# Four of the prompt tile's expert groups move from layer 0's expert stage into layer 1's input projection, summed on VectorE, with the prompt tile projected in a second pass

**Trace summary.** How to read it: one execution, slowest core, us unless ns; L and a number is a source line. 1 busy time by engine, 2 the same in 40 slices (tenths; PEclk the granted TensorE clock), 3 DMA queues, 4 the chain that set the end, 5 groups by cost and what they waited for, 6 DMA issues and landing times. The chain is left out here.

```text
span 4643.1 us, 47713 instructions
## 1 busy us (share of the span) xinstructions
PE 3702.2 (80%) x12086; PEld 1822.9 (39%) x12086; DVE 2973.8 (64%) x7241; ACT 741.8 (16%) x2082; POOL 2487.4 (54%) x2600
## 2 busy tenths in 40 slices
PE   6987858778878887888779777687878878888887
PEld 3456433334333433343234453333333334333332
DVE  3745676666766666777720356776766676676776
ACT  0011111111111111112100340111111111111111
POOL 0000047777767776777700100676777677777775
PEclk8988979999999999999989788899999999999999
DMA  6721269999999999999931003899999999999998
GB/s 244 264 87 18 77 247 409 404 403 394 405 400 403 390 404 398 388 409 408 405 108 47 24 0 107 333 408 400 405 388 405 400 391 403 398 407 386 409 404 348
DMA packets 445089, 1477.36 MB, mean 318 GB/s; under 512 B 48612, under 2 KB 69988, under 8 KB 444548
## 3 DMA queue, kind: packets, MB, share of 16 engines
q0 software_dynamic: 368640, 1342.34, 73.2%
q1 hardware_dynamic: 72004, 123.46, 7.9%
q10 hardware_dynamic: 4160, 8.39, 0.5%
HBM read 1469.20 MB, written 4.82 MB: 317 GB/s over the span
## 5 line engine op out<-in xcount | busy, mean ns | idle before, releaser
L1818 DVE SCALAR_TENSOR_TENSOR big<-big,ps 128x1024 f32<-128x1024 f32 x1280 | 1559.8, 1219 | 940.3 <-DMA big<-in_peer_u,qk 930.0
L1673 POOL DMA_INDIRECT big<-in_peer_u,qk x1264 | 1206.1, 954 | 394.8 <-issue 293.0
L1571 PE MATMUL ps<-big,y 128*128 128x512 f32 x1280 | 665.1, 673 | 343.0 <-ACT y L1632 258.0
L1680 POOL DMA_INDIRECT big<-in_peer_v,qk x632 | 597.2, 945 | 351.8 <-issue 157.2
L1571 PE MATMUL ps<-mod,diag 128*128 128x512 f32 x1248 | 610.9, 615 | 166.4 <-DMA mod<-in_peer_v,qk 166.4
L1571 PE MATMUL ps<-big,diag 128*128 128x512 f32 x1248 | 613.1, 620 | 157.3 <-DMA big<-in_peer_v,qk 156.5
L1680 POOL DMA_INDIRECT mod<-in_peer_v,qk x632 | 613.9, 971 | 198.3 <-issue 175.5
L1571 PE MATMUL ps<-mod,y 128*128 128x512 f32 x1280 | 569.9, 595 | 15.4 <-DMA mod<-in_peer_v,qk 15.4
L1571 PEld LDWEIGHTS ps<-big,y 128*128 128x128 f32 x1280 | 263.8, 214 | 743.1 <-issue 409.7
L1571 PEld LDWEIGHTS ps<-mod,diag 128*128 128x128 f32 x1248 | 215.0, 190 | 562.3 <-issue 470.5
L1571 PEld LDWEIGHTS ps<-big,diag 128*128 128x128 f32 x1248 | 216.8, 191 | 499.4 <-issue 421.0
(11 more groups left out here) (354 smaller groups left out, 3776.9 us busy)
## 6 DMA issues: line engine op xcount, KB each, us to landing
big<-in_peer_u,qk POOLq DMA_INDIRECT x1280, 9.1
mod<-modulation_rows SPq DMA_DIRECT2D x24, 512.0 KB, 10.7
wrk<-in_gla_w_in SPq DMA_DIRECT2D x6, 2048.0 KB, 8.0
lnw<-in_ada_w SPq DMA_DIRECT2D x14, 768.0 KB, 6.0
big<-in_peer_v,qk POOLq DMA_INDIRECT x648, 8.8
mod<-in_ada_w SPq DMA_DIRECT2D x40, 256.0 KB, 3.2
mod<-in_peer_v,qk POOLq DMA_INDIRECT x632, 9.5
qk<-in_ada_w SPq DMA_DIRECT2D x13, 768.0 KB
```

Of the source, the lines that this page charges most:

```text
L1571: mm = pe.matmul(m.ps[:, b + h, :], diag[r], ring_v[r % RV][:, h * HALF:(h + 1) * HALF], start=r == 0 and q % 2 == 0, stop=r == on_pe(n, q ...
L1673: pool.indirect_dma_start(ring_u[r % RU], None, u, bass.IndirectOffsetOnAxis(ap=expert[q % TURN][:, r:r + 1], axis=0)) \
L1680: pool.indirect_dma_start(ring_v[r % RV], None, v, bass.IndirectOffsetOnAxis(ap=expert[q % TURN][:, r:r + 1], axis=0)) \
L1818: dve.scalar_tensor_tensor(out=ring_u[r % RU], in0=ring_u[r % RU], scalar=1.0, in1=xm_ps, op0=ALU.mult, op1=ALU.mult, accum_out=act_u[q % ...
```

**Timings so far.**

| | before |
|---|---|
| median of 3 runs | 4643.23 us (4640.96 to 4643.24) |
| the profiled execution | 4644.88 us, span 4643.1 us |
| busy share of the span: TensorE, VectorE, ScalarE, GpSimd | 80%, 64%, 16%, 54% |
| software DMA queue (the gathers) | 1342.34 MB, 73.2% of the 16 engines' span |
| granted TensorE clock, mean | 0.933 |

**Reference program.**

```python
# D_MODEL = 1024; 128 prompt tokens + 512 latents = 5 tiles of 128 tokens; float32
# every sub-layer: x <- LayerNorm(alpha * x + gate * sublayer(x * (1 + scale) + shift))
def block(xt):                                   # one tile of 128 tokens
    qh = _f32(xt @ w_q).reshape(PEER_TBLOCK, PEER_HEADS, 2, PEER_HALF)
    s = jnp.einsum('thpd,hpnd->thpn', qh, _f32(subkeys))
    v_top, i_top = lax.top_k(s, PEER_TOPK)       # 8 heads, 16 of 128 per half
    ...
    sc, pos = lax.top_k(cand, PEER_TOPK)         # 16 experts of 16384 per head and token
    eidx = jnp.take_along_axis(cidx, pos, axis=-1).reshape(PEER_TBLOCK, PEER_HEADS * PEER_TOPK)
    gate = jax.nn.softmax(sc, axis=-1).reshape(PEER_TBLOCK, PEER_HEADS * PEER_TOPK)
    act = jax.nn.gelu(_f32(jnp.einsum('td,ted->te', xt, u_tab[eidx])))
    return jnp.einsum('te,ted->td', (gate * act).astype(xt.dtype), v_tab[eidx])
```

**Patch.**

`peer` of layer 0 leaves out the sums of heads 4 to 7 of tile 0, but still finds their experts, in periods that then route two groups. `project` is replaced by `project_beside`: there those four groups are gathered, in rings of four row buffers each, and both the `u` products and the `v` sums run on VectorE, while TensorE projects tiles 1 to 4. Then tile 0's sum is gated, added and normalised, and TensorE projects tile 0 in a second pass that loads all weight blocks again. Beyond that: the loops of `peer` are unrolled in both layers, the first query weights and the sub-keys are loaded in the output stage of the mixer, only three tiles are prepared ahead of the first routing, the first eight `v` gathers are issued ahead of the second group's, the four sum banks alternate by pair of groups instead of by tile, and buffers move. The middle of the diff is left out where it only renames.

```diff
-            sp.wait_ge(next_in, 64)
+            w_q = a["peer_w_q"][layer].rearrange("(k p) n -> p k n", p=P)
+            for e in range(2):
+                sp.dma_start(query_weights(m)[e], w_q[:, :, e * 2 * P:(e + 1) * 2 * P]).then_inc(next_in, 16)
+            sp.dma_start(sub_keys(m), a["subkeysT"][layer]).then_inc(next_in, 16)
+            sp.wait_ge(next_in, 112)
...
+DEFERRED = [(h, 0) for h in range(EH // 2, EH)]
+SLOTS_OWN = 6
+
+
+def row_of(buf, i):
+    return buf[:, i * D:(i + 1) * D]
+
+
+def query_weights(m):
+    return [m.big[:, 3 * e * D:(3 * e + 2) * D].rearrange("p (k n) -> p k n", k=KD) for e in range(2)]
+
+
+def sub_keys(m):
+    return m.big[:, 6 * D:8 * D].rearrange("p (g n) -> p g n", g=EH)
+
+
+def expert_slot(m, j):
+    return m.qk[:, j * TOPK:(j + 1) * TOPK].bitcast(U32)
+
+
+def gate_slot(m, j):
+    return m.route_gate[:, j * TOPK:(j + 1) * TOPK]
...
+    deferred = DEFERRED if layer == 0 else []
+    segments = [[(h + e, t) for t in range(NT) for e in range(2) if (h + e, t) not in deferred]
+                for h in range(0, EH, 2)]
+    work = [g for segment in segments for g in segment]
+    N = len(work)
+    first_of = [work.index(segment[0]) for segment in segments]
+    extra_at = {}
+    for j, g in enumerate(deferred):
+        extra_at[first_of[g[0] // 2] + 1 + 3 * (j % 2)] = g
+    routes, period_routes = list(work[0:2]), []
+    for i in range(N):
+        now = work[i + 2:i + 3] + ([extra_at[i]] if i in extra_at else [])
+        period_routes.append([routes.index(g) if g in routes else len(routes) + now.index(g) for g in now])
+        routes += now
+    route_of = [routes.index(g) for g in work]
+    slot_at = {g: SLOTS_OWN + j for j, g in enumerate(deferred)}
+    slot_at.update({g: i % SLOTS_OWN for i, g in enumerate(work)})
+    turn_of = lambda R: routes[R][0] // 2
+    last_use = {(turn_of(R), routes[R][0] % 2): R for R in range(len(routes))}
+
...
-    sum_bank = lambda q: 6 * (tile(q) % 2)
...
+    sum_bank = lambda i: 6 * (i // 2 % 2)
...
-            def sum_v(n, q, r):
-                G, b = n * TURN + q, sum_bank(q)
-                pair_ = pairs_at(n, q)
-                if r == 0 and q % 2 == 0:
-                    pe.wait_ge(summed, pair_ + NT - (1 if tile(q) else 0))
-                pe.wait_ge(landed_v[r % RV], (G * 2 + r // RV + 1) * 16)
-                pe.wait_ge(diagonals, G * TOPK + r + 1)
+            def sum_v(i, r):
+                b = sum_bank(i)
+                if r == 0 and i % 2 == 0 and i >= 4:
+                    pe.wait_ge(summed, NT + i // 2 - 1)
...
+            routed(0)
             for r in range(TOPK):
-                if r < RU:
-                    pool.sem_inc(gather_passed, 1)
-                    pool.indirect_dma_start(ring_u[r], None, u,
-                                            bass.IndirectOffsetOnAxis(ap=expert[0][:, r:r + 1], axis=0)) \
-                        .then_inc(landed_u[r], 16)
-                else:
-                    row_u(0, 0, r)
-            pool.wait_ge(prep.sem, prep.at(NT - 1, "shifted"))
...
+                row_u(0, r)
+            for r in range(RV):
+                row_v(0, r)
+            routed(1)
+            for r in range(RU):
+                row_u(1, r)
+            for r in range(HALF_ROWS, TOPK):
+                row_v(0, r)
+                row_u(1, r)
+            for i in range(1, N - 1):
+                routed(i + 1)
                 for r in range(TOPK):
...
-            with pool.Fori(0, TURNS - 1) as n:
-                for q in range(TURN):
-                    group(n, q, True)
-            for q in range(TURN - 1):
-                group(TURNS - 1, q, True)
-            last_group(TURN - 1)
...
+            for t in range(3):
                 prepare(t)
             for k in range(14):
-                route_piece(0, 0, k)
+                route_piece(0, k)
             for r in range(TOPK):
-                dot(0, 0, r)
-                route_piece(1, 1, r)
-                if r % 3 == 0 and r < 3 * NT:
-                    t = r // 3
+                dot(0, r)
+                if r < 14:
+                    route_piece(1, r)
+                if r in (0, 2):
+                    prepare(3 + r // 2)
+                if r >= 4 and r % 2 == 0 and r < 4 + 2 * NT:
+                    t = (r - 4) // 2
                     dve.wait_ge(prep.sem, prep.at(t, "scaled"))
                     dve.tensor_scalar(m.X[:, t, :], m.X[:, t, :], ALPHA, None, ALU.mult).then_inc(summed, 1)
             dve.wait_ge(rows_in, 16 * 4)
-            period(0, 0, True, True, False)
...
+            for i in range(N):
+                period(i)
...
+def project_beside(nc, m, a):
...
+    layer, RING_ = 1, 4
+    N = len(DEFERRED)
...
+    tiles = [1, 2, 3, 4, 0]
+    blocks = [(g, tiles[0:4]) for g in range(NG)] + [(g, tiles[4:]) for g in range(NG)]
+    units = [(n, g, t) for n, (g, ts) in enumerate(blocks) for t in ts]
+    done_with = [sum(len(ts) for _, ts in blocks[0:n + 1]) for n in range(len(blocks))]
+
+    ring_u = [m.lnw[:, 0], m.lnw[:, 1], row_of(m.big, 0), row_of(m.big, 1)]
+    ring_v = [row_of(m.big, 2), row_of(m.wrk, 8), row_of(m.big, 15), m.qk[:, D:2 * D]]
+    ln_rows = m.lnw
...
+        @block.sync
+        def _(sp):
+            for c in (1, 0):
+                for n in (1, 0):
+                    row = a["rows"][layer, c, n * D:(n + 1) * D]
+                    sp.dma_start(m.mod[:, n, c, :], row.partition_broadcast(P)).then_inc(rows_in[c], 16)
+            for n, (g, ts) in enumerate(blocks):
+                if n >= 2:
+                    sp.wait_ge(ps_full, done_with[n - 2])
+                sp.dma_start(m.W[:, n % 2], w[:, :, g * HALF:(g + 1) * HALF]).then_inc(w_full[n % 2], 16)
+                if n == 1:
+                    sp.dma_start(wg, w[:, :, NP_:NP_ + G]).then_inc(wg_full, 16)
+                if n == NG - 1:
+                    sp.wait_ge(used_u, N * TOPK)
+                    for e, name in enumerate(("g", "b")):
+                        sp.dma_start(ln_rows[:, e, :], a[f"ln_ffn_{name}"][0].partition_broadcast(P)).then_inc(ln_in, 16)
...
+            for r in range(TOPK):
+                row_u(0, r)
+            for j in range(1, N + 1):
+                if j < N:
+                    for r in range(RING_):
+                        row_u(j, r)
+                for r in range(TOPK):
+                    row_v(j - 1, r)
+                    if j < N and r + RING_ < TOPK:
+                        row_u(j, r + RING_)
...
+            def dot(j, r):
+                dve.wait_ge(landed_u[r % RING_], (j * (TOPK // RING_) + r // RING_ + 1) * 16)
+                dve.scalar_tensor_tensor(out=ring_u[r % RING_], in0=ring_u[r % RING_], scalar=1.0, in1=xm, op0=ALU.mult,
+                                         op1=ALU.mult, accum_out=act_u[j % 2][:, r:r + 1]).then_inc(used_u, 1)
...
+            def weights(j):
+                b = j % 2
+                dve.wait_ge(gelu_act.sem, gelu_act.at(j, "tanh"))
+                dve.scalar_tensor_tensor(out=wv[b], in0=tanh[b], scalar=1.0, in1=act_u[b], op0=ALU.add, op1=ALU.mult)\
+                    .then_inc(gelu.sem, 1)
+                dve.wait_ge(gelu.sem, gelu.at(j, "half"))
+                dve.tensor_tensor(wv[b], wv[b], gate_slot(m, SLOTS_OWN + j), ALU.mult).then_inc(gelu.sem, 1)
+                dve.wait_ge(gelu.sem, gelu.at(j, "weight"))
+
+            def sum_v(j, r):
+                i, weight = j * TOPK + r, wv[j % 2][:, r:r + 1]
+                dve.wait_ge(landed_v[r % RING_], (j * (TOPK // RING_) + r // RING_ + 1) * 16)
+                if i == 0:
+                    ins = dve.tensor_scalar(acc, ring_v[0], weight, None, ALU.mult)
+                else:
+                    dve.wait_ge(used_v, i)
+                    ins = dve.scalar_tensor_tensor(out=acc, in0=ring_v[r % RING_], scalar=weight, in1=acc,
+                                                   op0=ALU.mult, op1=ALU.add)
+                ins.then_inc(used_v, 1)
+
+            for k in range(4):
+                prepare(k)
+                if k < 3:
+                    for r in range(4 * k, 4 * k + 4):
+                        dot(0, r)
+            for r in range(12, TOPK):
+                dot(0, r)
+            argument(0)
+            for j in range(1, N + 1):
+                if j < N:
+                    for r in range(RING_):
+                        dot(j, r)
+                weights(j - 1)
+                for r in range(TOPK):
+                    sum_v(j - 1, r)
+                    if j < N and r + RING_ < TOPK:
+                        dot(j, r + RING_)
+                if j < N:
+                    argument(j)
+            dve.wait_ge(used_v, N * TOPK)
+            dve.tensor_tensor(acc, acc, gate_row, ALU.mult).then_inc(fin.sem, 1)
+            dve.wait_ge(fin.sem, fin.at(0, "gated"))
+            dve.tensor_tensor(m.X[:, 0, :], m.X[:, 0, :], acc, ALU.add).then_inc(fin.sem, 1)
+            dve.wait_ge(ln_in, 32)
```

(243 more changed lines are left out.)

281 lines of the change are left out of this document (153 added, 128 removed).

**Estimate beforehand.** The expert stage was taken as bound by gathers, layer 1's projection by TensorE. From 4643 us, minus 170 for the groups, plus 60 for the projection, minus 30 and 24 gave 4479; predicted 4480 us, 8 times in 10 between 4430 and 4545.

**Effect.** Change in run time: -2.3%.

The changed kernel takes 4536.22 us (median of 8 runs, 4533.31 to 4540.87) against 4643.41 us for the kernel before in the same runs: the ratio is 0.977, 95% interval 0.9759 to 0.978. It is 107 us faster. The prediction was 4480 us with a range of 4430 to 4545, so the time lies near the upper end of the range, and 56 us of the 163 us forecast did not come.

The account below looks back on a forecast made before the run.

Parts of the forecast that it names:

- The price of a group: Layer 0's expert stage: a group of 16 costs 42.5 us, so taking four out removes 170 us.
- the turns' boundaries: Expert stages: two tiles share a bank and the rate drops to 330 GB/s, about 5 us each, six times: 30.
- The projection stage: Layer 1's projection, bound by TensorE at 240 us, takes in the gathers and becomes about 300 us, 60 more.
- the last sum: Layer 1's projection stage: 67 MB of gathers and some 17 MB of weights at 400 GB/s, ending near 220 us.
- The second pass: Layer 1's projection stage: 6 units at about 7 us plus slow weight loads (50), and the small gate columns (15).
- The small gains: Expert stages of both layers: 30 us at the boundaries of turns and 24 us at the starts, 54 us forecast.
- the early start of an expert stage: Both layers: first gather 7 us earlier and GpSimd's 9.4 us wait filled, about 12 per layer, 24.
- The strongest way to a slower kernel: Layer 1's projection: rings of four with serial sums make some 440 us while small gains fail: 4673 us; slower 0.04.

**Why the prediction was right, and which sizes were off.**

**The direction and the main cause were right.** The kernel got 107 us faster because four of layer 0's 40 expert groups no longer take their turn in a stage bound by gathers, while a stage bound by TensorE had room for them. Leaving them out took 165 us from layer 0's expert stage (1724.5 us with the four groups put back and everything else changed, 1559.4 us without); doing them beside layer 1's projection and projecting the prompt tile in a second pass made that stage 95 us longer, 335.2 against 240.2 us; the rest of the change gave 36 us. That is 165 - 95 + 36 = 106 us.

**The price of a group was right within 3%.** 42.5 us each, read as 1200 us for 452 row products, makes 170 us; it was 165. Part of the 42.5 us was loss at the turns' boundaries, which the prediction also counted by itself, so a few microseconds stood in the sum twice.

**The projection stage was undersized: plus 60 us was forecast, plus 95 came.** This is the step that missed. The prediction put the last sum at 220 us of the stage, from 67 MB of gathers and some 17 MB of weights at 400 GB/s. That is right as a bound: the stage moved 87 MB up to the last sum, and at the 408 GB/s of the expert stages they take 214 us. But the last sum came at 259.8 us, at 336 GB/s on average: the stream had gaps and slow stretches, and I had priced a stream with none. Two of them were tried by an edit:

- ScalarE runs in order and had the first group's tanh behind the sixth projection unit, so VectorE, which was ready early, waited 20.8 us for it. With the tanh behind the third unit the kernel took 4523.8 us instead of 4536.2.
- With a fifth buffer in each of the two rings of row buffers the kernel took 4528.2 us, 8 less. In a stretch of 36 us in which nothing but gathers loads, the rate rose from 319 to 365 GB/s. It was not the landing of rows that held it: eight rows of 512 KB that land in 6 us could carry 700 GB/s. GpSimd issued the gathers back to back in that stretch, without waiting for a free buffer, one every 1.64 us with four buffers and one every 1.41 us with five, against 1.25 us in the expert stages; one row every 1.64 us is 320 GB/s. So the pace of its issue fits the rate in both, and how the fifth buffer made it faster is not shown.
- Both together, with the normalisation rows loaded behind two weight blocks instead of ahead of them, which is worth nothing by itself, gave 4513.3 us and a stage of 314 us. So 21 of the 35 us missed are shown. What is left, 236 us up to the last sum against 214, lies in the first 55 us (339 GB/s) and in the last 16 `v` rows, and what sets those was not isolated.

**The second pass was sized well.** With the gathers and sums left out but both passes kept, the stage took 254.9 us, only 15 us over the one-pass stage. In the changed kernel the stretch from the transposes of tile 0 to the stage's end is 64.5 us, where the prediction had 50 + 15. TensorE's idle 76.84 us between the passes is not a price of its own: it is VectorE's chain seen from TensorE. The trace does show half the clock after it: the granted share was 0.50 through the wait and the next transposes took 1.94 us for eight, and from 2445 to 2483 us it was 1.00 again.

**The small gains were oversized: 54 us forecast, 36 measured.** With nothing deferred the changed kernel took 4609.1 us, ratio 0.9921 (0.9904 to 0.9937). The failed step is the early start of an expert stage, which was to give 12 us in each layer: the first gather 7 us earlier, and the 9.4 us filled in which GpSimd waited for the second group's experts. I had taken the time up to the first routing for the load of the query weights, which the change loads ahead. The first gather came at the same place: 23.73 us after the first modulation in the kernel before (2891.12 to 2914.85), 23.69 us in the changed one (2804.33 to 2828.02). VectorE's timeline shows why, first in the kernel before, then in the changed one:

```profile
2905.14 0.49 DVE L1741 MAX8 qk<-qk 128x8 f32<-128x128 f32 x2 [1.96 <-ACT qk L1614]
```

```profile
2818.24 0.49 DVE L1657 MAX8 qk<-qk 128x8 f32<-128x128 f32 x2 [6.64 <-ACT qk L1529]
```

(L1741 and L1657 are the start of the routing, the search for a group's experts.) The first routing starts 14 us into the stage in both, when ScalarE hands over the scores. Preparing three tiles instead of five only turned 5 us of VectorE's work into 5 us of waiting. The chain is one of TensorE: transposes, a copy, then 32 matmuls that take 6.6 us. These started 5.70 us into the stage before and 5.61 us after, so waiting for the weights had cost nothing:

```profile
2896.82 6.60 PE L1547 MATMUL ps<-big,lnw 128*128 128x128 f32 x32 [1.19 <-ACT big L1604]
```

```profile
2809.94 6.58 PE L1465 MATMUL ps<-big 128*128 128x128 f32 x32 [1.10 <-ACT big L1519]
```

The rest of the gain can be read from the 1280 gathers of layer 1's expert stage, which are the same in both kernels. The 24th and the 1100th of them, first in the kernel before (its stage starts at 2891.06 us), then in the changed one (2804.29 us):

```profile
2953.89 0.94 POOL L1673 DMA_INDIRECT big<-in_peer_u,qk  x1 [0.31 <-issue]
...
4381.53 0.94 POOL L1673 DMA_INDIRECT big<-in_peer_u,qk  x1 [0.31 <-issue]
```

```profile
2862.84 1.01 POOL L1604 DMA_INDIRECT mod<-in_peer_v,qk  x1 [0.30 <-issue]
...
4274.51 0.94 POOL L1595 DMA_INDIRECT wrk<-in_peer_u,qk  x1 [0.30 <-issue]
```

Counted from the stage's start the 24th comes 4.3 us earlier, and the 1100th 20.3 us earlier (in layer 0, with the four groups put back, 3.7 and 17.8 us). So the start, with GpSimd's 9.4 us of waiting gone, gave about 4 us of the 12 forecast. Nearly all of the other 16 us appears behind the 320th, 640th and 960th gather, where a turn of 10 groups ends: about 5 us at each boundary, which is the forecast size. The waits of TensorE there for a bank that two tiles shared, four in each layer and 11 us each, are gone; which of the edits to the loops, the banks and the order of the `v` gathers earned the 5 us was not taken apart.

**The strongest way to a slower kernel did not happen.** It needed a projection stage of some 440 us, 200 longer than before; the stage grew by 95 us, 80 of them for the gathers and the serial sums and 15 for the second pass.

**What to carry to other kernels.**

A stage that leaves the DMA engines idle can take over traffic from a stage bound by them, and here the trade was worth 70 us net. Bytes over the full rate are only the lower bound of such a stage: then walk the serial chain of the engine that consumes the rows, ask at each step on which instruction of an in-order neighbour it waits, and divide a row's size by the time from one issue of a gather to the next, read from a stage where the other engines work as they will in the new one. When work is taken off the front of a stage, look for what releases the first critical instruction, and not for what runs beside it.

**What the runs showed of the hardware that I had not expected.**

GpSimd's gathers take longer in this stage: 152.03 us for 128 of them, 1.19 us each, against 0.95 us in the expert stages, where VectorE's second operand lies in PSUM. Two gathers of the changed kernel, and the dots that ran beside them:

```profile
2193.23 0.94 POOL L1899 DMA_INDIRECT lnw<-in_peer_u,qk  x1 [2.61 <-DVE lnw L1937]
...
2197.44 1.99 POOL L1899 DMA_INDIRECT big<-in_peer_u,qk  x1 [1.20 <-DVE big L1937]
```

```profile
2193.25 1.23 DVE L1937 SCALAR_TENSOR_TENSOR lnw<-lnw,wrk 128x1024 f32<-128x1024 f32 x1 [0.83 <-DMA lnw<-in_peer_u,qk]
...
2197.39 1.23 DVE L1937 SCALAR_TENSOR_TENSOR big<-big,wrk 128x1024 f32<-128x1024 f32 x1 [0.76 <-DMA big<-in_peer_u,qk]
```

The gather that started 0.02 us ahead of the dot took its usual 0.94 us; the one that started 0.05 us behind a dot with both operands in SBUF took 1.99 us, about one dot longer, and neither dot was slowed. It is so throughout this part of the stage: 58 of the 128 gathers took more than 1.05 us, and each of them started while a 128x1024 operation of VectorE ran; those that started outside one took 0.94 us. In 400 us of layer 1's expert stage in the kernel before (3000 to 3400 us), about 150 gathers started inside such an operation and took 0.96 us on average. The Trainium skill, "SBUF — State Buffer", section "SBUF: two separate sides", says that VectorE and GpSimd share a pair of ports as an exclusive lock, taken by whichever starts first, and counts a VectorE operation with two SBUF inputs among those that take it against a GpSimd operation that reads SBUF. These rows agree, as far as the gather is such a reader: the experts' numbers that it goes by lie in SBUF. Whether the 30 us of longer issues cost the stage anything was not tried, for example with the token in PSUM. The traces speak for it: in the stretch with gathers alone 15 of 22 issues were longer than 1.05 us with four buffers and the rate was 319 GB/s, and 10 of 25 were with five buffers, at 365 GB/s.
